# ScalarE's turn in a prompt attention loop: a block's output moved ahead of the second exponential and of the wide copy

## The chip, the cores and the metric

The kernel runs on one core of a Trainium2 chip. The metric is device time in microseconds (us), the median of the runs shown. The engines named below are TensorE (PE; its weight loads are PEld), VectorE (DVE), ScalarE (ACT), GpSimd (POOL) and SyncE (SP).

## The reference, cut to what matters

The program is a two-layer encoder step over 1024 prompt frames and 8 x 16 sample frames. Layer 1 holds the differential attention, and the change lies in its prompt part: 8 heads, 8 tiles of 128 queries, keys visible up to the query's chunk of 64.

```python
s = einsum('bqhjd,bkhjd->bhjqk', q, k_all) * (DA_DH ** -0.5)      # j = 0, 1: two maps of one head
p = softmax(where(mask, s + bias, -inf), axis=-1)
a = p[:, :, 0] - lam * p[:, :, 1]
o = einsum('bhqk,bkhe->bqhe', a, v_all)
...
o = rmsnorm(o, g_head) * (1.0 - lam_init)
```

## The kernel before

Everything before and behind the prompt attention (projections, the recurrent mixer, both feed-forward parts, the sample attention) is left as it is. The prompt attention is a loop of 64 steps, written out in Python, one for each pair of a query tile i = n // 8 and a head h = n % 8. A step has (i + 1) * 128 keys, so it grows with i. Steps 0 to 31 (i = 0 to 3) have at most 512 keys and are called narrow here. Steps 32 to 63 (i = 4 to 7) have 640 to 1024 keys and are called wide: their probabilities, transposed, don't fit into the one PSUM bank that is there for them (bank 6) and go through it in two parts.

What happens to step n, with the line of each instruction:

- PE `scores(n)` (L1055) makes two maps of scores in PSUM.
- DVE `maximum(n, 0)` and `maximum(n, 1)` (L1321) add the bias, negate, and find the row's extreme; they write to SBUF.
- ACT `exps(n, 0)` and `exps(n, 1)` (L1210) are the exponentials, each with its row sum.
- DVE `combine(n)` (L1331, L1333, L1336) subtracts map 1 from map 0.
- PE `turn(n, False)` (L1085) transposes the first four key tiles into bank 6. ACT `copies(n)` (L1218) copies them to the tile PTS. For a wide step PE `turn(n, True)` (L1085 too) transposes the rest into the same bank, and ACT `copies_wide(n)` (L1223) copies them.
- PE `values(n)` (L1101) multiplies with the values and writes to bank 7.
- ACT `outs(n)` (L1231 and L1232) takes the output out of bank 7, scaled, and squares it for the norm; `a_ev` is its semaphore.

After every head 5 and head 7 from i = 1 on (14 times in the loop, and twice behind it) PE also transposes four finished and normed heads of the query tile before (`out_half`, L1067) through bank 7, and DVE copies them out (L1341, semaphore `o_cp`). `values` of that turn waits for this copy. Once for each query tile POOL norms eight outputs (`normed`, L1013 to L1018).

Each engine does its work in an order written out by hand, and waits for semaphores in that order. PE in its turn n does `scores(n + 1)`, `out_half` if there is one, `turn(n - 1, False)`, `values(n - 2)`, `turn(n - 1, True)`. DVE in its turn n does `maximum(n, 0)`, the copy of an `out_half` if there is one, `maximum(n, 1)`, `combine(n - 1)`. ACT's turn is the one that is printed below. These waits of PE touch the change:

```python
def out_half(c):   ...  pe.wait_ge(o_cp, c)         # called behind pe.wait_ge(a_ev, n - 2)
def turn(n, second):
    ... second:  pe.wait_ge(a_cp, n + 1)
    ... first:   pe.wait_ge(a_c, n + 1); pe.wait_ge(a_cp, n); pe.wait_ge(a_cpb, wides(n - 1))
def values(n, outs_turned):
    pe.wait_ge(a_cp, n + 1); pe.wait_ge(a_cpb, wides(n)); pe.wait_ge(a_ev, n); pe.wait_ge(o_cp, outs_turned)
```

`combine(n)` waits for both exponentials of n, and for `a_ev` of three steps back. `a_c`, `a_cp` and `a_cpb` are counted up by `combine`, `copies` and `copies_wide`.

Of the kernel before, what the change touches and what calls it, by code (L numbers as in the profile page):

```python
# [140 lines left out]
def build(nc, x_prompt, x_sample, state_C, state_n, state_m, cache_k, cache_v, norm_g, mlstm_w_in,  # L141
# [4 lines left out]
    with ctx, nc.allow_non_contiguous_dma(reason="a few gates, stabilisers and tables of rows"):  # L146
# [248 lines left out]
        def tile(i):  # L395
            return slice(i * P, (i + 1) * P)
# [523 lines left out]
        def head_tile(n):  # L920
            return n % DH, n // DH
# [6 lines left out]
        def wide(n):  # L928

            return n >= 4 * DH  # L930

        def wides(n):

            return max(n - 4 * DH + 1, 0)
# [6 lines left out]
        def stat(n, c, w=1):  # L941
            return ST[:, 12 * (n % 2) + c:12 * (n % 2) + c + w, n // 2 % 2]

        def probs(n, j):
            return P1[n % 2] if j else P0[n % 3]
# [259 lines left out]
        def attention_act(act):  # L1205
            def exps(n, j):
                w = (n // DH + 1) * P
                p = probs(n, j)
                act.wait_ge(a_m[j], n + 1)
                act.activation(p[:, 0:w], p[:, 0:w], ACT.Exp, bias=stat(n, 4 + j), scale=-1.0, accum_out=stat(n, 6 + j))  # L1210
                act.drain().then_inc(a_e[j], 1)

            def copies(n):
                nk = min(n // DH + 1, 4)
                act.wait_ge(a_pt, n + 1)
                if n >= 2:
                    act.wait_ge(a_o, n - 1)
                act.activation(PTS[n % 2][:, 0:nk, :].rearrange("p k q -> p (k q)"), PS[:, 6, 0:nk * P], ACT.Copy).then_inc(a_cp, 1)  # L1218

            def copies_wide(n):  # L1220
                nk = n // DH + 1
                act.wait_ge(a_ptb, wides(n))
                act.activation(PTS[n % 2][:, 4:nk, :].rearrange("p k q -> p (k q)"), PS[:, 6, 0:(nk - 4) * P], ACT.Copy).then_inc(a_cpb, 1)  # L1223

            def outs(n):
                h, i = head_tile(n)
                act.wait_ge(a_o, n + 1)
                if h == 0 and i >= 2:
                    act.wait_ge(a_rstd, i - 1)

                act.activation(F1[:, h, tile(i)], PS[:, 7, 0:P], ACT.Copy, scale=stat(n, 8))  # L1231
                act.activation(JNK[:, :], PS[:, 7, 0:P], ACT.Square, scale=stat(n, 8),  # L1232
                               accum_out=SSQ[:, i % 2, h:h + 1])
                act.drain().then_inc(a_ev, 1)

            act.wait_ge(nsv_sent, VSTORED)
            act.wait_ge(w_split, U0["out_a"] + 3)
            act.wait_ge(lam_dve, 1)
            act.activation(LAM[:, 2:4], LAM[:, 0:2], ACT.Exp).then_inc(lam_act, 1)
            exps(0, 0)  # L1240
            for n in range(NI + 3):
                if n < NI:
                    exps(n, 1)
                if 2 <= n < NI + 2 and wide(n - 2):
                    copies_wide(n - 2)
                if n >= 3:
                    outs(n - 3)
                if 1 <= n <= NI:
                    copies(n - 1)
                if n + 1 < NI:  # L1250
                    exps(n + 1, 0)
            act.wait_ge(a_o, NI)

            def s_keys(m):
                act.wait_ge(s_kt, m + 1)
                if m:
                    act.wait_ge(s_sc, m)
                act.activation(KTS[:, 0:2, :], PS[:, 0:2, :], ACT.Copy).then_inc(s_kta, 1)

            s_keys(0)  # L1260
            for m in range(NM):
                act.wait_ge(s_m_, m + 1)
                if m:
                    act.wait_ge(s_pt, m)
                act.activation(PSM[:, :], PS[:, 4:6, :].rearrange("p b c -> p (b c)")[:, 0:PAST + SL], ACT.Exp,
                               bias=stat(m, 4), accum_out=stat(m, 6))
                act.drain().then_inc(s_e, 1)
                if m + 1 < NM:
                    s_keys(m + 1)
                act.wait_ge(s_pt, m + 1)  # L1270
                if m:
                    act.wait_ge(s_o, m)
                act.activation(PTC[:, :, :], PS[:, 6, :].rearrange("p (t r) -> p t r", t=4), ACT.Copy).then_inc(s_pta, 1)
            act.wait_ge(s_od, NM)
            act.activation(SQS[:, :].rearrange("p (h t) -> p h t", h=DH), F1[:, :, SEQ:T], ACT.Square).then_inc(e_sq, 1)
            act.wait_ge(e_sum, 1)
            act.activation(RSS[:, :], PS[:, 0:2, :].rearrange("p b c -> p (b c)"), ACT.Ln, bias=EPSC[:, 0:1],
                           scale=1.0 / P)
            act.drain()
            act.activation(RSS[:, :], RSS[:, :], ACT.Exp, scale=-0.5).then_inc(e_rt, 1)  # L1280
# [600 lines left out]
        def _(act):  # L1881
# [192 lines left out]
            values("k_a", NSA, kp, ks, UNITS["v_m"], True)  # L2074
            values("v_a", NSA, vp, vs, UNITS["v_m"] + UNITS["k_a"], True)
            attention_act(act)
            high_plain(act, high, "a")
            act.wait_ge(x_split, 6 * KT)
# [254 lines left out]
```

## Time and profile before

| what | value |
|---|---|
| median of 3 runs | 3312.23 us (3311.97 to 3322.31) |
| profiled execution, its own time | 3314.61 us |
| profiled execution, span | 3312.7 us |
| busy share PE, PEld, DVE, ACT, POOL | 93%, 89%, 38%, 21%, 29% |
| prompt attention, about | 1940 to 2204 us of the span |

The span is the time from the first to the last instruction in the trace, 1.9 us less than the execution's own time. Busy shares are means over stages with different limits, so the prompt attention is to be read from its own stretch.

### The profile page before, as it was taken

To read this page: it belongs to the slowest core of one execution; us is meant where nothing else is said; L and a number is where in the kernel's file an instruction comes from. 1 tells how busy PE (TensorE), PEld (TensorE's weight loads), DVE (VectorE), ACT (ScalarE), POOL (GpSimd) and SP (SyncE) were. 2 spreads that over 40 slices of the span, in tenths; PEclk is the share of its full clock that TensorE was granted. 3 is DMA by queue.
4 is the path that set the end of the run, shared out by engine and by line. 5 is a ranking of instruction groups with operands and counts; after the bars stand their busy time and mean duration, and the time that the engine had idled before them with its cause. 6 is when DMAs were issued, how large, how long until landed. Compare 5 with 4: busy or idle time off the path is not lost.

```text
span 3312.7 us, 45400 instructions
## 1 busy us (share of the span) xinstructions
PE 3094.8 (93%) x18477; PEld 2933.6 (89%) x18477; DVE 1244.5 (38%) x1551; ACT 708.6 (21%) x1212; POOL 951.1 (29%) x509
## 2 busy tenths in 40 slices
PE   6999988889999999998899978878989999999998
PEld 6999877879999999998799955656969999999998
DVE  4100254343333333334431047855253333333335
ACT  4111343241000000002210047744140000000003
POOL 2333100323333333333232322110433333333331
PEclk8999887999999999999999979999989999999999
DMA  4122301301111111111212321037211111111111
GB/s 156 39 80 60 96 29 36 114 26 45 39 43 44 38 44 40 42 44 38 78 47 83 92 79 39 14 114 256 96 30 40 45 38 44 41 41 44 38 45 64
DMA packets 237697, 200.92 MB, mean 61 GB/s; under 512 B 8545, under 2 KB 202494, under 8 KB 237074
## 3 DMA queue, kind: packets, MB, share of 16 engines
q1 hardware_dynamic: 194402, 147.93, 14.3%
q10 hardware_dynamic: 43184, 51.46, 4.6%
q8 instruction: 76, 1.25, 0.2%
q14 instruction: 35, 0.29, 0.0%
HBM read 166.30 MB, written 33.06 MB: 60 GB/s over the span
## 4 chain that ended last, share of the span: by engine, by line
PE 84%; DVE 7%; ACT 3%; issue 3%; ACTq 1%; DMA 1%; DVEq 1%; POOL 0%; POOLq 0%; SPq 0%
PE PS L1664 24%; PE PS L1668 24%; PE PS L1670 24%; PE PS L1101 1%; DVE XLO L2125 1%; DVE P L1321 1%; PE PS L1055 1%; PE PS L1135 1%; DVE F L2132 1%; PE PS L523 1%; PE PS L1760 1%; DVE F L2136 1%; PE PS L500 1%; PE PS L1085 1%; ACT P L1210 1%
## 5 line engine op out<-in xcount | busy, mean ns | idle before, releaser
L1664 PE MATMUL PS<-XHI,WHI 128*128 128x384 f32 x3672 | 850.0, 339 | 77.5 <-DVE XLO L2125 44.7
L1602 POOL TENSOR_TENSOR WHI<-WRAW,ZERO 128x1024 fp32r<-128x1024 f32 x197 | 373.5, 1896 | 1792.5 <-PE PS L1664 1738.2
L1668 PE MATMUL PS<-XLO,WHI 128*128 128x384 f32 x3672 | 841.0, 337 | 0.0
L1670 PE MATMUL PS<-XHI,WLO 128*128 128x384 f32 x3672 | 840.5, 336 | 0.0
L1664 PEld LDWEIGHTS PS<-XHI,WHI 128*128 128x128 f32 x3672 | 655.9, 190 | 98.9 <-issue 64.3
L1668 PEld LDWEIGHTS PS<-XLO,WHI 128*128 128x128 f32 x3672 | 661.1, 189 | 0.0
L1670 PEld LDWEIGHTS PS<-XHI,WLO 128*128 128x128 f32 x3672 | 661.0, 190 | 0.0
L1604 POOL TENSOR_TENSOR WLO<-WRAW,WHI 128x1024 fp32r<-128x1024 f32 x197 | 489.7, 2486 | 30.4 <-issue 6.9
L2203 DVE TENSOR_TENSOR F<-F,PS 128x1152 f32<-128x1152 f32 x176 | 238.2, 1354 | 278.3 <-PE PS L1670 278.3
L1988 ACT ACTIVATE HHI<-HF 128x1152 fp32r<-128x1152 f32 x44 | 51.4, 1169 | 990.4 <-DVEq L2184 990.4
L1664 PE MATMUL PS<-HHI,WHI 128*128 128x384 f32 x1056 | 244.2, 339 | 5.3 <-DVE HLO L2186 5.3
L1668 PE MATMUL PS<-HLO,WHI 128*128 128x384 f32 x1056 | 244.1, 339 | 0.0
L1670 PE MATMUL PS<-HHI,WLO 128*128 128x384 f32 x1056 | 243.9, 339 | 0.0
L2183 DVE TENSOR_TENSOR HF<-PS,SG 128x1152 f32<-128x1152 f32 x44 | 59.7, 1357 | 367.8 <-PE PS L1670 367.4
L1664 PEld LDWEIGHTS PS<-HHI,WHI 128*128 128x128 f32 x1056 | 190.6, 189 | 6.3 <-DVE HLO L2186 5.9
L1670 PEld LDWEIGHTS PS<-HHI,WLO 128*128 128x128 f32 x1056 | 191.4, 189 | 0.0
L1668 PEld LDWEIGHTS PS<-HLO,WHI 128*128 128x128 f32 x1056 | 190.8, 189 | 0.0
L2171 DVE TENSOR_TENSOR SG<-PS,RS 128x1152 f32<-128x1152 f32 x44 | 59.7, 1358 | 301.9 <-PE PS L1670 278.5
L2186 DVE TENSOR_TENSOR HLO<-HF,HHI 128x1152 fp32r<-128x1152 f32 x44 | 138.3, 3144 | 56.4 <-ACT HHI L1988 56.4
L1983 ACT ACTIVATE SG<-SG 128x1152 f32<-128x1152 f32 x44 | 51.4, 1168 | 472.5 <-DVEq L2172 472.2
L2177 DVE TENSOR_TENSOR SG<-SG,RS 128x1152 f32<-128x1152 f32 x44 | 103.3, 2348 | 31.3 <-ACTq L1984 31.3
L1321 DVE CUSTOM_DVE_ANT_0 P<-PS,BROW 128x128 f32<-128x128 f32 (+7 forms) x128 | 96.7, 755 | 27.0 <-PE PS L1055 14.2
(301 smaller groups left out, 2456.6 us busy)
## 6 DMA issues: line engine op xcount, KB each, us to landing
WRAW<-in_ffn_w_in_dram SPq DMA_DIRECT2D x88, 512.0 KB, 3.8
WRAW<-in_ffn_w_out_dram SPq DMA_DIRECT2D x44, 512.0 KB, 3.6
KC<-in_cache_k_dram SPq DMA_DIRECT2D x16, 1024.0 KB, 10.4
VC<-in_cache_v_dram SPq DMA_DIRECT2D x16, 1024.0 KB, 6.9
WRAW<-in_mlstm_w_in_dram SPq DMA_DIRECT2D x24, 512.0 KB, 3.9
xs_scratch<-F ACTq DMA_DIRECT2D x2, 4608.0 KB, 12.7
F<-xs_scratch ACTq DMA_DIRECT2D x2, 4608.0 KB, 13.9
WRAW<-in_kv_w_dram SPq DMA_DIRECT2D x16, 512.0 KB, 3.9
```

The lines of the kernel that those rows point to most:

```text
L1321: dve.tensor_tensor_reduce(probs(n, j)[:, 0:w], sflat(n, j, w), BROW[n % 2][:, SEQ - w:], -1.0, 3e38, ALU.add, ALU.min, stat(n, 4 + j))
L1602: pool.tensor_tensor(WHI[par][:, :, :], WRAW[par][:, :, :], bc(bc(ZERO[:, 0], KT), P), ALU.add)
L1604: pool.tensor_tensor(WLO[par][:, :, :], WRAW[par][:, :, :], WHI[par][:, :, :].bitcast(F32), ALU.subtract).then_inc(w_split, 1)
L1664: mm = pe.matmul(out[:, c, :], wh, rhs_hi[:, chunk(c)], start=first, stop=False)
L1668: pe.matmul(out[:, c, :], wh, rhs_lo[:, chunk(c)], start=False, stop=False)
L1670: mm = pe.matmul(out[:, c, :], wl, rhs_hi[:, chunk(c)], start=False, stop=last)
L1983: act.activation(SG[:, :, :], SG[:, :, :], ACT.Silu)
L2171: dve.tensor_tensor(SG[:, :, :], G(o), rs, ALU.mult).then_inc(group_free[o % 2], 1)
L2177: dve.tensor_tensor(SG[:, :, :], SG[:, :, :], RS[:, :].rearrange("p (c t) -> p c t", c=NC), ALU.mult)
L2183: dve.tensor_tensor(HF[:, :, :], G(o), SG[:, :, :], ALU.mult).then_inc(group_free[o % 2], 1)
L2186: dve.tensor_tensor(HLO[:, t, :].rearrange("p (c t) -> p c t", c=NC), HF[:, :, :], HHI[:, t, :].rearrange("p (c t) -> p c t", c=NC).bitcas ...
L2203: dve.tensor_tensor(f, f, G(o), ALU.add).then_inc(group_free[o % 2], 1)
```

## The change

In ACT's turn n, `outs(n - 3)` moves from behind `exps(n, 1)` and `copies_wide(n - 2)` to the front of the turn. No instruction is added or taken away, no wait is changed, and no other engine's order is touched.

```diff
             exps(0, 0)
             for n in range(NI + 3):
+                if n >= 3:
+                    outs(n - 3)
                 if n < NI:
                     exps(n, 1)
                 if 2 <= n < NI + 2 and wide(n - 2):
                     copies_wide(n - 2)
-                if n >= 3:
-                    outs(n - 3)
                 if 1 <= n <= NI:
                     copies(n - 1)
                 if n + 1 < NI:
                     exps(n + 1, 0)
```

## Rows read from the trace of the kernel before

**Rows 1.** Windows: us; busy us and (instructions) by engine; clock granted; DMA share, GB/s.

```profile
1988.30:2014.00 25.70, 19.67 (x113) 11.77 (x114) 18.95 (x58) 20.49 (x64) 7.21 (x11) 1.00 0.13 42
...
2043.00:2075.50 32.50, 27.73 (x191) 19.40 (x190) 25.18 (x58) 26.17 (x73) 7.28 (x11) 1.00 0.11 34
```

**Rows 2.** Waits of PE, 1938 to 2200: us in total, times, longest us.

```profile
PE PS L1085 <- DVE P L1336: 12.7, 20, 1.5
PE PS L1067 <- ACTq L1234: 12.4, 14, 2.7
...
PE PS L1085 <- ACT PTS L1223: 1.8, 3, 0.8
```

**Rows 3.** Timeline of one wide step (i = 4): start, us, engine, line [idle before].

```profile
2046.55 0.60 ACT L1218 ACTIVATE PTS<-PS 128x512 f32<-128x512 f32 x1 [0.20 <-PE PS L1085]
...
2046.63 1.35 PE L1101 MATMUL PS<-VP,PTS 128*128 128x128 f32 x10
...
2048.06 0.83 ACT L1210 ACTIVATE P<-P,ST 128x640 f32<-128x640 f32 x1
...
2048.80 0.18 ACT L1210 ACTIVATION_READ_ACCUMULATOR P<-P,ST 128x1 f32 x1
...
2049.08 0.28 ACT L1223 ACTIVATE PTS<-PS 128x128 f32<-128x128 f32 x1
2049.25 0.36 ACT L1231 ACTIVATE F<-PS,ST 128x128 f32<-128x128 f32 x1
...
2049.50 0.63 PE L1085 MATMUL PS<-CST,P 128*128 128x128 f32 x4
...
2049.75 0.21 ACT L1232 ACTIVATION_READ_ACCUMULATOR LQ<-PS,ST 128x1 f32 x1
2050.16 0.60 ACT L1218 ACTIVATE PTS<-PS 128x512 f32<-128x512 f32 x1 [0.20 <-PE PS L1085]
```

**Rows 4.** Timeline of ACT: copies at the borders of blocks, and the next one.

```profile
2014.02 0.60 ACT L1218 ACTIVATE PTS<-PS 128x512 f32<-128x512 f32 x1 [0.54 <-PE PS L1085]
2017.20 0.60 ACT L1218 ACTIVATE PTS<-PS 128x512 f32<-128x512 f32 x1 [0.15 <-PE PS L1085]
...
2042.94 0.60 ACT L1218 ACTIVATE PTS<-PS 128x512 f32<-128x512 f32 x1 [0.54 <-PE PS L1085]
...
2075.45 0.60 ACT L1218 ACTIVATE PTS<-PS 128x512 f32<-128x512 f32 x1 [0.45 <-PE PS L1085]
2079.38 0.60 ACT L1218 ACTIVATE PTS<-PS 128x512 f32<-128x512 f32 x1 [0.20 <-PE PS L1085]
...
2112.63 0.60 ACT L1218 ACTIVATE PTS<-PS 128x512 f32<-128x512 f32 x1 [0.38 <-PE PS L1085]
2116.91 0.60 ACT L1218 ACTIVATE PTS<-PS 128x512 f32<-128x512 f32 x1 [0.23 <-PE PS L1085]
...
2164.41 0.60 ACT L1218 ACTIVATE PTS<-PS 128x512 f32<-128x512 f32 x1 [1.36 <-PE PS L1085]
2169.14 0.60 ACT L1218 ACTIVATE PTS<-PS 128x512 f32<-128x512 f32 x1 [0.27 <-PE PS L1085]
...
2186.91 0.60 ACT L1218 ACTIVATE PTS<-PS 128x512 f32<-128x512 f32 x1 [1.21 <-PE PS L1085]
```

**Rows 5.** Timeline of a turn with an out_half (i = 6), in which values waits.

```profile
2132.53 0.60 ACT L1218 ACTIVATE PTS<-PS 128x512 f32<-128x512 f32 x1 [1.20 <-PE PS L1085]
...
2133.23 1.80 PE L1101 MATMUL PS<-VP,PTS 128*128 128x128 f32 x14 [0.73 <-ACT PTS L1218]
...
2134.25 1.04 ACT L1210 ACTIVATE P<-P,ST 128x896 f32<-128x896 f32 x1
```

**Rows 6.** Timeline of DVE and POOL: combine alone, and beside POOL's norm.

```profile
2077.53 1.02 DVE L1336 SCALAR_TENSOR_TENSOR P<-P,ST,P 128x768 f32<-128x768 f32 x1
...
2081.43 1.90 POOL L1018 TENSOR_TENSOR F<-F,RSTD 128x1024 f32<-128x1024 f32 x1 [0.16 <-issue]
2081.47 2.68 DVE L1336 SCALAR_TENSOR_TENSOR P<-P,ST,P 128x768 f32<-128x768 f32 x1
```

## The prediction

> **What bounds the stretch now.** The change touches 260 of 3313 us, so I read that stretch alone, and began with its windows. In the narrow block i = 2 PE is busy 19.7 of 25.7 us and ACT 20.5; in the wide block i = 4 PE 27.7 and ACT 26.2 of 32.5, both at the full clock of 2.4 GHz (granted 1.00) [rows 1]. No engine is full, so what sets a step is a loop through several of them, and the shares don't say which.
>
> The table of waits names the candidates [rows 2]. PE waits 12.7 us (20 times) for DVE's combine before a transpose, 12.4 us (14 times) before an out_half for ACT's outs, and only 1.8 us (3 times) for the wide copy. The 14 waits are exactly the 14 turns with an out_half. The change aims at them, whatever else it does: outs is what a_ev counts.
>
> The timeline of one wide step then shows what the table of waits hides [rows 3]. The reader is to follow five events in a ring:
> - copies starts at 2046.55; the second exponential starts at 2048.06, 1.51 later (a first one lies between);
> - the wide copy starts at 2049.08, 1.02 after that, and ends at 2049.36;
> - the next first transpose needs bank 6 back, so it waits for that copy: it starts at 2049.50, 0.14 after the copy's end;
> - the next copies starts at 2050.16, 0.66 after the transpose.
>
> The sum is 1.51 + 1.02 + 0.42 + 0.66 = 3.61, which is the step (2046.55 to 2050.16). Outs is not in the ring: it runs from 2049.25 to 2049.96 while PE transposes, and is over 0.20 us before the next copies. It is covered. The wait for the wide copy looks small in the table only because the combine is ready at about the same moment; an idle time is put down to whoever came last.
>
> **What the change does, part by part.** It adds no work. It moves three ACT instructions with a drain, of 0.71 us (2049.25 to 2049.75 + 0.21); behind a drain the next instruction begins 0.10 later (the accumulator read ends at 2048.98, the wide copy begins at 2049.08) [rows 3]. So outs in front of an exponential costs ACT 0.81.
>
> *Wide steps, the ring.* In the new order the ring is copies, exponential, outs, exponential, wide copy, transpose, copies. Outs is now in it, and what covered it, PE's transpose, is left with nothing beside it on ACT: the copies that follows outs in the old order now follows the wide copy and must wait for that transpose. Each ordinary wide step is 0.81 longer. The shortest ones before are 3.61 for i = 4 [rows 3], 2079.38 - 2075.45 = 3.93 for i = 5, and 2169.14 - 2164.41 = 4.73 for i = 7 [rows 4]; for i = 6 I take 4.28, close to the middle of the last two (4.33). New: 4.42, 4.74, 5.09 and 5.54.
>
> Before, 30 wide steps (from the copies of step 32 to that of step 62) took 2186.91 - 2042.94 = 143.97 [rows 4], 4.80 each, well over those shortest ones, because of out_half turns (ACT idles 1.20 before copies, not 0.20) and of POOL's norm. New, if nothing else is in the way: 8 x (4.42 + 4.74 + 5.09) + 6 x 5.54 = 147.2, and 3 x 0.4 because the last exponentials of a block already have the next width: 148.4. That is +4.4. In this sum the old stalls are gone. For the out_halfs the reason is that outs ends an exponential and a wide copy (about 1.4 us) before the transpose could start, so the 0.66 of an out_half fits in between.
>
> *What is late next.* An out_half still delays values: it needs bank 7, which the DVE copy must leave first, and that copy sits behind a maximum. In the trace, in such a turn, values starts 0.70 after copies and ends at 2135.03, but the second exponential starts at 2134.25 [rows 5]. There outs would stand now, and would wait 0.78 with the second exponential behind it. For the ordinary step the same reading gives no wait: values ends at 2047.98 and the second exponential began at 2048.06 [rows 3], a margin of only 0.08. I take 0.1, 0.35, 0.9 and 1.2 us for each of the out_half turns of i = 4, 5, 6 and 7 (the number of matmuls in values grows, and for i = 7 PE's own work is near the new step), two of each and one for i = 7: 0.2 + 0.7 + 1.8 + 1.2 = +3.9. Bounds: 0, and 7 x 1.2 = 8.4.
>
> *Wide steps, POOL's norm.* A combine that takes 1.02 alone takes 2.68 when it meets the norm's multiply on POOL, 1.90 long [rows 6]. Before, it sits in the step. Now DVE has 4.74 - 3.94 = 0.80 of slack per step (3.94 from combine to combine, 2077.53 to 2081.47), so the 1.66 is taken up within about two steps, and I count nothing; without that cover it is 0.9 for each of four norms, 3.6. The Trainium skill (SBUF — State Buffer, SBUF: two separate sides) says that a GpSimd instruction and a VectorE one with two SBUF inputs exclude each other for the whole instruction. This trace agrees with that, 2.68 against 1.02; the rule by itself would keep the 1.66 in each of the four blocks, and the sum would then be up to 6.6 higher, if the slack did not exist.
>
> *Narrow steps.* There is no wide copy, and so no such ring. ACT is full in an ordinary one: 2017.20 - 2014.02 = 3.18 from copies to copies at i = 3, with 0.15 idle, against 2042.94 - 2014.02 = 28.92 for the eight of that block [rows 4]. At 3.18 (and 0.3 for the wider last ones) the block would be 25.7, so at most 3.2 is to be had, and some 9 us over the three blocks with out_halfs. The order does not change ACT's total. What falls away is the wait of the out_half for outs, about 1.0 for each of six; what comes is outs waiting for values in the same turns, as above, and DVE is nearly as full as ACT (it must also fit in the copy of 0.75). I take -2, a third of the 6 x 1.0; bounds -7 and +1.
>
> *Tail.* The last steps have no scores and no first exponentials; a wide copy is later by outs in two steps, while the last values no longer waits for outs behind the wide copy. I take -1, bounds -3 and +1. What follows the loop (norm, two out_halfs, sample attention) only shifts. The SP transfers that the loop releases land in tiles that are read behind it.
>
> **Sum.** +4.4 + 3.9 - 2 - 1 = +5.3 us. Span 3312.7 + 5.3 = 3318.0; that execution 3314.6 + 5.3 = 3319.9. The median of the runs is 2.4 below the profiled execution, so the median becomes 3312.2 + 5.3 = 3317.5 us.
>
> **Rivals.**
> - *A, the wide copy has room (faster).* If the transpose really waits for the combine and not for the wide copy, delaying that copy costs nothing and PE's 12.4 us at the out_halfs come back: 3312.2 - 12.4 = 3300. For it: 12.7 us of waits against 1.8 [rows 2]. Against it: the ring adds up to the step to 0.01, so the copy has no room. It decides if the wide copy had 0.81 of slack in most wide steps. 0.12.
> - *B, outs waits for values in every wide step (slower).* The margin is 0.08 [rows 3]. If values is later by half of what the out_half turn shows (0.78), each of the 23 ordinary wide steps loses 0.4: +9.2, so 3312.2 + 5.3 + 9.2 = 3327. It decides when values comes later than 0.1 behind copies. Against it: DVE and PE have more slack in the new order, so nothing should delay values there. 0.14.
> - *C, nothing happens.* If ACT is simply full, as in the narrow steps, its total counts and the order doesn't: 3312. For it: ACT's 26.2 of 32.5 us busy at i = 4 with drains on top [rows 1]. Against it: the copies before a transpose's end must be waited for, and that wait has no more work in it. 0.10.
>
> **How the numbers follow.** My forecast has 0.64: 3317.5, with its own range of 3308 to 3324 from the bounds above (low: no waits at values, narrow -7: 5.3 - 3.9 - 5 = -3.6; high: 8.4 for 3.9, narrow 0, a little of the norms: +11.8). No more than 2 in 10 may lie outside, so A and the far part of B stay out: 3307 to 3325. About 0.3% (9.9 us) is what a measurement of this kernel tells from no change. Slower by more takes B and the upper end of my range, 0.14 + 0.08 = 0.22; faster by more takes A, 0.11; within it 0.67.
>
> **What would show it.** After, ordinary wide steps should be 4.4, 4.7, 5.1 and 5.5 from copies to copies. PE's wait for ACTq at L1067 should be nearly gone. PE should wait for the wide copy (L1085 from L1223) some 15 us or more where it was 1.8. ACT should wait before L1231 for PE's L1101, in the out_half turns alone. The time from the copies of step 32 to that of step 62 should be near 152, and the part before step 32 shorter by about 2. My forecast is wrong if the wide steps keep their length (A, C), if L1231 waits in ordinary turns (B), or if the granted clock falls in this stretch: PE will be less busy in the wide blocks, though in the narrow block of i = 2, with PE busy 77% of the time, it was granted 1.00 [rows 1].

## The result, and the profile after

The changed kernel takes 3323.68 us (median of 10 runs, 3320.02 to 3326.36) against 3315.28 us (median of 10, 3311.97 to 3322.31): +8.4 us, ratio 1.0025 with a 95% interval of [1.0016, 1.0034]. So it is slower, by less than the 0.3% that counted as a difference. The forecast was +5.3 us. As an absolute time it was 3317.5, 6.2 too low; 3.1 of that is the kernel before, whose median is 3315.28 over 10 runs where the forecast started from 3312.23 over 3.

The span of the profiled execution is 3323.5 us, 10.8 us longer than before, but not all of that comes from the change. The loop can be cut out of either trace: from the first copies (L1218) to the last outs (L1231). These are timeline rows of ACT in the changed kernel (start, us): the copies of steps 0, 32 and 62, and the last outs.

```profile
1953.14 0.28 ACT L1218 ACTIVATE PTS<-PS 128x128 f32<-128x128 f32 x1 [1.02 <-PE PS L1085]
...
2048.51 0.60 ACT L1218 ACTIVATE PTS<-PS 128x512 f32<-128x512 f32 x1 [0.52 <-PE PS L1085]
...
2201.50 0.60 ACT L1218 ACTIVATE PTS<-PS 128x512 f32<-128x512 f32 x1 [1.24 <-PE PS L1085]
...
2212.09 0.37 ACT L1231 ACTIVATE F<-PS,ST 128x128 f32<-128x128 f32 x1 [2.16 <-PE PS L1101]
```

And these are the two ends of the loop in the kernel before; the copies of its steps 32 and 62 are in [rows 4].

```profile
1946.55 0.28 ACT L1218 ACTIVATE PTS<-PS 128x128 f32<-128x128 f32 x1 [1.03 <-PE PS L1085]
...
2199.02 0.37 ACT L1231 ACTIVATE F<-PS,ST 128x128 f32<-128x128 f32 x1 [2.49 <-PE PS L1101]
```

The differences of these starts give the parts of the loop (us):

| part of the loop | before | after | change | forecast |
|---|---|---|---|---|
| narrow (copies 0 to copies 32) | 96.39 | 95.37 | -1.0 | -2 |
| wide (copies 32 to copies 62) | 143.97 | 152.99 | +9.0 | +8.3 |
| tail (copies 62 to last outs) | 12.11 | 10.59 | -1.5 | -1 |
| loop | 252.47 | 258.95 | +6.5 | +5.3 |

The other 4.3 us of the span lie where no instruction changed: the loop starts 6.6 us later, and what follows it is 2.3 shorter. In the kernels below the loop starts anywhere from 1947.1 to 1953.2, so I compare loops, and use medians for the total. A loop that is 6.5 us longer is 0.20% of the time, inside the interval of the ratio.

**TensorE's clock.** The forecast named a fall of the granted clock in this stretch as a sign that it was wrong, so it has to be looked at. In the narrow part the mean is 0.87 in both traces. In the wide part it is 1.00, until near the loop's end it falls once in each trace. These are the windows in which it fell, in the kernel before and in the changed one (us, busy us by engine, granted clock, DMA share), and the one instruction of `values` that lies in it:

```profile
2186.91:2191.00 4.09, 3.63 (x19) 3.66 (x20) 1.89 (x4) 0.60 (x1) 0.00 (x0) 0.58 0.00 0
2200.50:2204.00 3.50, 3.50 (x18) 3.50 (x19) 1.19 (x1) 0.60 (x1) 0.00 (x0) 0.52 0.00 0
...
2187.37 3.50 PE L1101 MATMUL PS<-VP,PTS 128*128 128x128 f32 x16 [0.50 <-DVE F L1341]
2201.26 3.20 PE L1101 MATMUL PS<-VP,PTS 128*128 128x128 f32 x16
```

In those windows the granted clock is mostly at the lower of its two levels, 1.2 GHz. In the 3 us before, PE was busy for 1.09 us (before) and 1.11 us (changed). `values` took 3.50 and 3.20 us where it takes 1.95 a few steps earlier. The cost is nearly the same in both loops, an estimate of 1.6 us from these durations, so the +6.5 stands. But it does not fall in the same part: before, it is all in the tail; in the changed kernel the transposes of step 62 ran slowly too (1.05 us where they take 0.63), ahead of the last copies of the wide part. The kernels e4 and e9 below have the same order in the wide steps and a granted clock of 1.00 to the end of the loop: their last wide step takes 5.39 where the changed kernel has 5.82, their wide parts 152.6 and 152.5, and their tails 9.4. So about 0.4 of the +9.0 is the clock's, and the order's own share is +8.6.

The wide step after. These are timeline rows of the changed kernel, the same ring as in [rows 3], one step of i = 4:

```profile
2052.94 0.60 ACT L1218 ACTIVATE PTS<-PS 128x512 f32<-128x512 f32 x1 [0.81 <-PE PS L1085]
2053.44 0.82 ACT L1210 ACTIVATE P<-P,ST 128x640 f32<-128x640 f32 x1
...
2054.51 0.37 ACT L1231 ACTIVATE F<-PS,ST 128x128 f32<-128x128 f32 x1 [0.16 <-issue]
...
2055.32 0.83 ACT L1210 ACTIVATE P<-P,ST 128x640 f32<-128x640 f32 x1
...
2056.35 0.28 ACT L1223 ACTIVATE PTS<-PS 128x128 f32<-128x128 f32 x1
...
2056.77 0.63 PE L1085 MATMUL PS<-CST,P 128*128 128x128 f32 x4 [1.35 <-ACT PTS L1223]
...
2057.43 0.60 ACT L1218 ACTIVATE PTS<-PS 128x512 f32<-128x512 f32 x1 [0.81 <-PE PS L1085]
```

Outs starts at 2054.51 and the second exponential at 2055.32: 0.81. The step shown takes 4.49 (2052.94 to 2057.43); the ordinary ones beside it take 4.43. From the wide copy's start to copies it is 1.08, as before (2049.08 to 2050.16), but ACT now idles in 0.81 of it where it idled 0.20. The work that stood beside PE's transpose no longer stands there: outs has lost its cover.

The waits, from 1938 to 2212 us (us in total, times, longest), of PE and then of ACT:

```profile
PE PS L1085 <- ACT PTS L1223: 26.2, 29, 1.5
PE PS L1085 <- DVE P L1336: 12.9, 14, 2.7
...
PE PS L1067 <- ACTq L1234: 4.1, 7, 1.1
...
ACT F L1231 <- PE PS L1101: 11.7, 15, 2.4
```

PE's wait for the wide copy is 26.2 us where it was 1.8, and the wait at the out_halfs 4.1 where it was 12.4 [rows 2]. ACT's wait for values (L1231 from L1101) is of a new kind: before, there was one such wait, at the very end (2.49, above).

### The profile page after: what moved, and what is told of

The parts are those of the page before. It is cut to its first block, busy times and chain, and to the rows that moved or that the text cites. A ratio compares the mean times of both kernels' runs of the same rounds, so it can differ in the third digit from the quotient of the medians.

```text
span 3323.5 us, 45400 instructions
## 1 busy us (share of the span) xinstructions
PE 3096.0 (93%) x18477; PEld 2937.5 (88%) x18477; DVE 1246.7 (38%) x1551; ACT 711.3 (21%) x1212; POOL 953.0 (29%) x509
## 4 chain that ended last, share of the span: by engine, by line
PE 84%; DVE 6%; ACT 4%; issue 3%; ACTq 1%; DMA 1%; DVEq 1%; POOL 0%; POOLq 0%; SPq 0%
PE PS L1664 24%; PE PS L1668 24%; PE PS L1670 24%; DVE XLO L2125 1%; PE PS L1101 1%; ACT P L1210 1%; DVE F L2132 1%; PE PS L1135 1%; DVE F L2136 1%; PE PS L1085 1%; PE PS L523 1%; PE PS L500 1%; ACTq L1211 1%; PE PS L1760 1%; PE PS L1055 1%
## 5 line engine op out<-in xcount | busy, mean ns | idle before, releaser
L1664 PE MATMUL PS<-HHI,WHI 128*128 128x384 f32 x1056 | 244.5, 340 | 5.3 <-DVE HLO L2186 5.3
L1670 PE MATMUL PS<-HHI,WLO 128*128 128x384 f32 x1056 | 243.8, 339 | 0.0
L1321 DVE CUSTOM_DVE_ANT_0 P<-PS,BROW 128x128 f32<-128x128 f32 (+7 forms) x128 | 96.7, 755 | 35.6 <-PE PS L1055 22.7
## 6 DMA issues: line engine op xcount, KB each, us to landing
xs_scratch<-F ACTq DMA_DIRECT2D x2, 4608.0 KB, 12.7
```

The costliest lines, as they stand in the source:

```text
L1321: dve.tensor_tensor_reduce(probs(n, j)[:, 0:w], sflat(n, j, w), BROW[n % 2][:, SEQ - w:], -1.0, 3e38, ALU.add, ALU.min, stat(n, 4 + j))
L1664: mm = pe.matmul(out[:, c, :], wh, rhs_hi[:, chunk(c)], start=first, stop=False)
L1670: mm = pe.matmul(out[:, c, :], wl, rhs_hi[:, chunk(c)], start=False, stop=last)
```

## The experiments

The same four numbers for every kernel, taken from its own trace in the same way. "Total" is the difference of the medians of its call, with the ratio and its interval; a single run is marked. The diffs are against the kernel before; e2 and e9 have the changed order on top of the diff shown.

| kernel | narrow | wide | tail | loop | total |
|---|---|---|---|---|---|
| before | 96.4 | 144.0 | 12.1 | 252.5 | |
| changed | 95.4 | 153.0 | 10.6 | 259.0 | +8.4, 1.0025 [1.0016, 1.0034] |
| e1 outs between | 96.4 | 150.6 | 11.4 | 258.4 | +8.7, 1.0025 [1.0014, 1.0036] |
| e2 new order, no square | 95.4 | 144.6 | 8.7 | 248.6 | -3.4 (one run) |
| e3 old order, no square | 96.4 | 142.2 | 10.2 | 248.8 | -2.4 (one run) |
| e4 new order, wide only | 96.4 | 152.6 | 9.4 | 258.4 | +9.8, 1.0031 [1.0019, 1.0042] |
| e5 new order, narrow only | 95.5 | 144.0 | 12.3 | 251.7 | -2.8, 0.9997 [0.9988, 1.0006] |
| e6 wide copy first | 96.4 | 146.9 | 12.1 | 255.4 | +2.8, 1.0009 [1.0000, 1.0018] |
| e7 wide copy, then outs first | 95.4 | 140.1 | 10.3 | 245.8 | -4.3, 0.9989 [0.9979, 0.9998] |
| e8 outs first where waited for | 92.9 | 141.9 | 9.7 | 244.5 | -7.0, 0.9981 [0.9972, 0.9991] |
| e9 new order, no norm multiply | 92.4 | 152.5 | 9.4 | 254.2 | +5.5 (one run) |
| e10 old order, no norm multiply | 96.4 | 141.2 | 11.6 | 249.1 | -6.2 (one run) |
| e11 e8, and the wide copy first there | 92.9 | 140.8 | 10.1 | 243.8 | -6.9, 0.9978 [0.9969, 0.9987] |
| e12 e11, and DVE's copy ahead of a maximum | 96.7 | 141.9 | 10.2 | 248.8 | -3.1, 0.9992 [0.9982, 1.0001] |

The fall of the clock near the loop's end is in the traces of before, changed, e1, e3, e5, e6 and e10, and not in those of e2, e4, e7, e8, e9, e11 and e12. Where it is missing, tail and loop are shorter by about 1.6 us for that reason alone (estimated above), so the wide and narrow columns are the ones to compare. In e3 it reaches back into the last wide step (granted 0.88).

### e1: is it the ring, or the late exponential?

```diff
                 if n < NI:
                     exps(n, 1)
+                if n >= 3:
+                    outs(n - 3)
                 if 2 <= n < NI + 2 and wide(n - 2):
                     copies_wide(n - 2)
-                if n >= 3:
-                    outs(n - 3)
```

> Outs stands between the second exponential and the wide copy, in all steps. Ring theory (outs costs a wide step wherever it lies between two copies on the way to the wide copy): ordinary wide steps as long as in the changed kernel, 4.42 / 4.75 / 5.07 / 5.4 us for i = 4 to 7, but outs no longer waits for values, so the 30 wide steps take about 150 us (before 144.0, changed 153.0); narrow steps as before; total +4 to +6 us. Rival (the loss comes from the second exponential being late for the combine): the exponential stands where it stood, so the wide steps take 144 us and the total is as before.

Measured: wide 150.6, loop +6.0, total +8.7. Ordinary steps are 4.43, 4.75, 5.07 and 5.39 us. Copies and the next copies at i = 4, ACT's timeline of e1, with outs behind the second exponential:

```profile
2052.56 0.60 ACT L1218 ACTIVATE PTS<-PS 128x512 f32<-128x512 f32 x1 [0.81 <-PE PS L1085]
...
2054.06 0.83 ACT L1210 ACTIVATE P<-P,ST 128x640 f32<-128x640 f32 x1
...
2055.09 0.37 ACT L1231 ACTIVATE F<-PS,ST 128x128 f32<-128x128 f32 x1
...
2055.90 0.28 ACT L1223 ACTIVATE PTS<-PS 128x128 f32<-128x128 f32 x1
2056.99 0.60 ACT L1218 ACTIVATE PTS<-PS 128x512 f32<-128x512 f32 x1 [0.81 <-PE PS L1085]
```

The second exponential is back in its old place (1.50 behind copies), and the step is 4.43 all the same. The rival theory is refuted: what costs is outs ahead of the wide copy, wherever it is there. The 2.4 us between 153.0 and 150.6 are for the greater part outs' waits for values, which e1 doesn't have in these steps, less what its later out_halfs cost. The total came out above the expected +4 to +6, with the loop at its upper edge; the interval of the ratio is about 3.6 us to either side.

### e2 and e3: the same work taken out of either order

Both leave out the square and its row sum in the wide steps, so that the norm's sums there are old ones.

```diff
+                if i < 4:
-                act.activation(JNK[:, :], PS[:, 7, 0:P], ACT.Square, scale=stat(n, 8),
-                               accum_out=SSQ[:, i % 2, h:h + 1])
+                    act.activation(JNK[:, :], PS[:, 7, 0:P], ACT.Square, scale=stat(n, 8),
+                                   accum_out=SSQ[:, i % 2, h:h + 1])
```

> The changed order; for query tiles 4 to 7 outs leaves out the square and its row sum, so that the norm's sums there are old ones. Outs then costs ACT 0.46 instead of 0.81 us. Ring theory: outs is in the ring, each ordinary wide step is 0.35 shorter, the 30 wide steps 9 to 11 us shorter than the changed kernel's 153.0, about 143. Rival (only ACT's total counts): the same here, but also in the next run.

> The order before; the same square left out for query tiles 4 to 7. Ring theory: outs was hidden beside the transpose, ordinary wide steps stay at 3.61 / 3.93 / 4.3 / 4.7; only the out_half turns gain 0.35 each, so the 30 wide steps take about 141 (before 144.0). Rival (only ACT's total counts): 9 to 11 us shorter, 134.

Copies and the next copies at i = 4, ACT's timeline of e2 (the changed order):

```profile
2053.58 0.60 ACT L1218 ACTIVATE PTS<-PS 128x512 f32<-128x512 f32 x1 [0.81 <-PE PS L1085]
...
2057.66 0.60 ACT L1218 ACTIVATE PTS<-PS 128x512 f32<-128x512 f32 x1 [0.81 <-PE PS L1085]
```

and of e3 (the order before):

```profile
2047.88 0.60 ACT L1218 ACTIVATE PTS<-PS 128x512 f32<-128x512 f32 x1 [0.20 <-PE PS L1085]
...
2051.49 0.60 ACT L1218 ACTIVATE PTS<-PS 128x512 f32<-128x512 f32 x1 [0.55 <-PE PS L1085]
```

In the new order the step falls from 4.43 to 4.08, by the whole 0.35. In the old one it stays at 3.61, and the 0.35 turns into idle time (0.20 to 0.55). The 30 wide steps lose 8.4 us in the new order (8.0 against e4, whose clock did not fall either) and 1.8 in the old one, where e3's slow clock hides some tenths. That shows where outs stands: in an ordinary step the same 0.35 us is worth all or nothing. It also settles rival C: ACT's total is not what bounds. The wide parts came out 1.6 and 1.2 above what I expected; in e2 outs' waits for values grew as outs got shorter, which is part of it.

### e4 and e5: the change in one half only

```diff
             for n in range(NI + 3):
+                late = n < 34            # e4; e5 has n >= 34
+                if n >= 3 and not late:
+                    outs(n - 3)
                 ...
-                if n >= 3:
+                if n >= 3 and late:
                     outs(n - 3)
```

> Outs comes first only in turns 34 and up (those with a wide copy); narrow turns as before. Forecast's split: the 30 wide steps take 153 as in the changed kernel, the steps before that as before (96.4 from the copies of step 0 to that of step 32, changed 95.4); total +7 to +9 us, some 1 us worse than the change. Rival (the change's loss has nothing to do with the wide copy): about half of it is gone.

> Outs comes first only in turns below 34. Forecast: the 32 narrow steps 1 to 2 us shorter than before (95.4 against 96.4), the wide ones as before (144.0); total -1 to -2 us, hardly to be told from no change. Rival (in narrow steps the earlier output is worth the whole wait of the out_half, 6 x 1.0): -5 us or more.

Measured: e4's wide part is 152.6 and its narrow part 96.4; e5's are 144.0 and 95.5. The two halves don't touch each other, and the loss is all in the wide one. e4's total of +9.8 lies just above the expected +7 to +9 and can't be told from it. e5's total can't be told from no change: the difference of its medians is -2.8, but its ratio says -1.0.

### e6: the wide copy first

```diff
+                if 2 <= n < NI + 2 and wide(n - 2):
+                    copies_wide(n - 2)
                 if n < NI:
                     exps(n, 1)
-                if 2 <= n < NI + 2 and wide(n - 2):
-                    copies_wide(n - 2)
                 if n >= 3:
                     outs(n - 3)
```

> The wide copy goes to the front of the turn; outs stays behind the second exponential, in its old place. Ring theory: the ring is now copies, exponential, wide copy, transpose, and is shorter by an exponential, so ACT's own total, DVE or PE set the step; ordinary wide steps 0 to 0.2 shorter than before, but out_half turns still wait for outs behind the exponential: 30 wide steps 141 to 144. Rival (the wide copy never was what bound): 144 or more.

This expectation failed: 146.9, longer than before, total +2.8 (an interval that reaches down to no change). The waits from 1938 to 2210 us, of PE and then of ACT, show what came in:

```profile
PE PS L1067 <- ACTq L1234: 12.4, 14, 2.7
...
PE PS L1101 <- ACTq L1234: 9.2, 24, 1.5
...
PE PS L1085 <- ACT PTS L1223: 0.8, 1, 0.8
...
ACT PTS L1223 <- PE PS L1085: 20.1, 26, 4.0
```

PE no longer waits for the wide copy (0.8), as the ring theory says. But ACT now waits for the second transpose in front of that copy (20.1 us, 26 times; before 6.0, 3 times), with the exponential and outs behind it, and outs is then late: PE waits for it in front of values (9.2 us, 24 times; before 5.7, 13 times). One ring was opened and another closed.

### e7: the wide copy, then outs, then the exponential

```diff
+                if 2 <= n < NI + 2 and wide(n - 2):
+                    copies_wide(n - 2)
+                if n >= 3:
+                    outs(n - 3)
                 if n < NI:
                     exps(n, 1)
-                if 2 <= n < NI + 2 and wide(n - 2):
-                    copies_wide(n - 2)
-                if n >= 3:
-                    outs(n - 3)
```

> The turn starts with the wide copy and then outs, both ahead of the second exponential. Ring theory: outs is out of the ring again (the transpose starts behind the wide copy and the exponential covers it), and out_half gets its output early; the new wait of outs for values in out_half turns (about 0.9 each) stays: 30 wide steps 138 to 142 us, total -3 to -6 us. Rival (outs ahead of the second exponential costs in itself): 150 or more.

Measured 140.1, total -4.3. Outs is ahead of the second exponential here as in the change, and the wide steps are 13 us shorter than the change's. So outs early is good; what was wrong with it was the wide copy behind it. Wide part and total are in the expected ranges.

### e8: outs first only in the 14 turns in which PE waits for it

```diff
             for n in range(NI + 3):
+                early = n >= 3 and n < NI and out_turn(n) is not None
+                if early:
+                    outs(n - 3)
                 ...
-                if n >= 3:
+                if n >= 3 and not early:
                     outs(n - 3)
```

> Outs comes first only in the 14 turns in which PE has an out_half; in the others it stays in its old place. Ring theory: only 8 wide turns pay 0.81 and each wins back about 1.0 of the out_half's wait, and the outs that would have waited for values is that of the next turn, in its old place: 30 wide steps 140 to 143, narrow 1 to 3 shorter, total -2 to -5 us. Rival: no gain, because the out_half's wait goes over to the copies of its own turn.

Measured: narrow 92.9 (3.5 shorter), wide 141.9, loop -8.0, total -7.0, ratio 0.9981 [0.9972, 0.9991]. The steps that hold an out_half turn go from 3.81 to 3.00 (i = 2) and from 4.23 to 3.36 and 3.39 (i = 3), while in the wide blocks the 0.81 is paid for, 4.63 to 4.43 (i = 4). The step behind them gives a part back, 3.39 where it was 3.08 (i = 2), 3.60 and 4.04 where it was 3.28 and 3.50 (i = 3). It pays less than in the change, since its outs is in its old place, behind the exponential, and hardly waits for values (one wait of 0.18). Narrow part and total came out better than expected (1 to 3 shorter, -2 to -5).

Not all of it is the order's. Of the 2.1 us that the wide steps win, 1.5 are in the block of i = 5, and they are the norm's: one step takes 3.99 where it took 5.51. Rows of DVE and POOL there, to be read beside [rows 6]:

```profile
2080.14 1.02 DVE L1339 SCALAR_TENSOR_TENSOR P<-P,ST,P 128x768 f32<-128x768 f32 x1
...
2080.20 2.72 POOL L1018 TENSOR_TENSOR F<-F,RSTD 128x1024 f32<-128x1024 f32 x1 [0.16 <-issue]
```

The same two instructions meet, but now the combine takes 1.02 and POOL's multiply is the one that gets longer, and nothing waits for that: without the multiply the step takes 3.98 (e10). Which of the two is held up changed with a shift of 0.1 us between their starts, so those 1.5 us are luck; the 3.5 of the narrow steps are not, as e10 shows that the norm costs nothing there in the old order and e8's steps at the norm are as they were (2.92 and 3.24).

### e9 and e10: POOL's norm, in either order

Both leave out the multiply, so that the prompt's outputs are not normed.

```diff
-                pool.tensor_tensor(o, o, bc(RSTD[:, i % 2, :], P), ALU.mult).then_inc(a_on, 1)
-                pool.drain()
+                pool.drain().then_inc(a_on, 1)
```

> The changed order; POOL leaves out the multiply of the eight outputs by their norm (L1018), so that the prompt's outputs are not normed. My forecast counted the norm at nothing in the wide steps of the new order (DVE has slack), and at nothing new in the narrow ones. By the changed kernel's trace the narrow steps 17 to 18 and 25 to 26 have 4.54 and 4.40 us where 2.93 and 3.24 stood before: if that is the norm meeting the combine, the 32 narrow steps fall from 95.4 to about 92.6; the 30 wide steps stay at 152 to 153. Rival (the long steps are outs waiting for values): narrow stays at 95.4.

> The order before, with the same multiply left out. If the norm sits in the wide steps of the old order (5.51, 5.91 and 6.07 where the neighbours have 3.93, 4.28 and 4.85), the 30 wide steps fall from 144.0 to about 139.5, and the narrow ones stay at 96.4. Rival (the norm's multiply is hidden there too): 144.

In the changed kernel one narrow step takes 4.54 us where it took 2.93. The timeline of DVE and POOL there:

```profile
1997.77 1.96 DVE L1333 SCALAR_TENSOR_TENSOR ST<-ST,LAM 128x1 f32<-128x1 f32 x1
1997.81 1.90 POOL L1018 TENSOR_TENSOR F<-F,RSTD 128x1024 f32<-128x1024 f32 x1 [0.16 <-issue]
```

An instruction on one column, 0.22 in the median, takes 1.96 beside POOL's multiply, which starts 0.04 after it. Without that multiply the changed kernel's narrow part is 92.4, 3.0 shorter, and both long steps are gone (2.93 and 3.24). In the order before, the narrow part doesn't change at all (96.36 against 96.39): there the multiply fell between two such instructions. In the wide part it is the other way round: 2.8 us in the old order (I had expected 4.5), and in the new one nothing. The changed kernel's 153.0 against e9's 152.5 seems to say 0.5, but 0.4 of that is the slow clock in its last step; e4, with the multiply and with the clock at 1.00, has 152.6.

### e11: both, where waited for

```diff
+                early = n >= 3 and n < NI and out_turn(n) is not None
+                if early:
+                    if wide(n - 2):
+                        copies_wide(n - 2)
+                    outs(n - 3)
                 if n < NI:
                     exps(n, 1)
-                if 2 <= n < NI + 2 and wide(n - 2):
+                if not early and 2 <= n < NI + 2 and wide(n - 2):
                     copies_wide(n - 2)
-                if n >= 3:
+                if n >= 3 and not early:
                     outs(n - 3)
```

> Only in the 14 turns with an out_half the turn starts with the wide copy (where there is one) and then outs, both ahead of the second exponential; all other turns as before. Ring theory: the out_half turn loses the 0.81 that it still paid in the last run, so of the steps 4.43, 4.80, 5.26 and 5.71 each becomes about 3.6, 4.1, 4.5 and 5.1; 30 wide steps about 137, narrow 92.9, total -10 to -13 us, ratio about 0.9965. Rival (another loop takes over at once, PE's own work above all): no shorter than 141.9, total -6 to -8.

Measured: wide 140.8, not 137; total -6.9, 0.9978 [0.9969, 0.9987]. The rival was right on the total, and the kernel can't be told from e8. The first out_half steps of the four wide blocks do fall as expected, to 3.65, 4.07, 4.97 and 5.45, but the steps behind them rise, to 4.29, 4.96, 5.64 and 6.31 (e8: 3.62, 4.28, 5.35, 6.06). PE's wait in front of values for DVE's copy is 12.6 us, where e8 has 7.8.

### e12: DVE takes the out_half out ahead of a maximum

```diff
-                if n < NI:
-                    maximum(n, 0)
                 if 1 <= n <= NI and out_turn(n - 1) is not None:
                     out_half(out_turn(n - 1))
+                if n < NI:
+                    maximum(n, 0)
```

> The last kernel (wide copy and outs first in the out_half turns), and in those turns DVE takes the out_half out of bank 7 ahead of the first maximum instead of behind it. If values' wait for that copy (12.6 us of PE's waits in the last kernel) is what is late next, values starts up to a maximum (0.7 to 1.2 us) earlier, and the step behind each out_half turn (4.29, 4.96, 5.64, 6.31) falls by some 0.3 to 0.5: 30 wide steps 138, total 2 to 4 us shorter than the last kernel. Rival (the maximum that is now behind the copy is late for the combine, and the combine for the transpose): DVE idles while PE transposes, the steps get longer by up to 0.7 each: 30 wide steps 145, as long as before or longer.

Measured: wide 141.9 and narrow 96.7, 3.8 longer than e11's; loop 5.0 longer, total -3.1. The waits of DVE from 1945 to 2195 us:

```profile
DVE F L1346 <- PE PS L1067: 11.2, 14, 1.8
...
DVE P L1326 <- PE PS L1055: 5.6, 14, 0.7
```

DVE (L1346 is L1341 of the other kernels) idles 11.2 us for PE's transposes, with both maxima and the combine behind; in e11 that was 0.6. PE's wait for the copy did fall, to 6.4, and its wait for the combine rose from 11.8 to 18.2. So the rival came true in kind, though not in size (it had 145). But not all of the 3.8 is this wait: the granted clock fell once more in e12's narrow part, from about 1980.8 to 1984.2, and the step that lies in it takes 3.61 where e11 has 2.67; in the blocks of i = 2 and 3 the same step is no longer than e11's. About 0.9 of the 3.8 is the clock's by that.

## Why the forecast was right

**The ring.** This is the part that carried the forecast, and it held. Forecast 4.42, 4.74, 5.09 and 5.54 for an ordinary wide step; the trace after has 4.43, 4.75, 5.07 and 5.40. Only the last is off: the step before that I started from had idle time of its own in it (its second exponential began 0.19 late for a maximum, and ACT idled 0.27 before copies, not 0.20). e1 shows that it is the place ahead of the wide copy that costs, and e2 beside e3 that outs was covered before and is not now.

**What is late next.** I took 3.9 us for outs waiting for values around the out_half turns of the 30 steps. The wait falls in the step behind each out_half, and seven of these lie in the 30 steps. ACT's waits at L1231 there are 0.23, 0.47, 0.71, 0.95, 1.19 and 1.42, the seventh 0.00, and 0.15 in one other turn: 5.1. Rows of one such turn (i = 6), PE, DVE and ACT, show the order of it:

```profile
2142.83 0.66 PE L1067 MATMUL PS<-CST,F 128*128 128x128 f32 x4
...
2144.25 0.75 DVE L1341 TENSOR_SCALAR F<-PS,LAM 128x512 f32<-128x512 f32 x1
2144.41 0.60 ACT L1218 ACTIVATE PTS<-PS 128x512 f32<-128x512 f32 x1 [0.81 <-PE PS L1085]
...
2145.15 1.80 PE L1101 MATMUL PS<-VP,PTS 128*128 128x128 f32 x14 [0.77 <-ACT PTS L1218]
...
2146.99 0.37 ACT L1231 ACTIVATE F<-PS,ST 128x128 f32<-128x128 f32 x1 [0.95 <-PE PS L1101]
```

Values starts when DVE's copy ends at 2145.00, whatever the note in brackets says of L1218, and outs stands 0.95 before its end at 2146.95. Rival B (this wait in ordinary turns as well) did not come: one wait of 0.15.

**The norm.** This is the step that failed: "I count nothing" for the wide steps was right (0.1 of a possible 3.6, by e9 against e4), but I looked for the norm in the wide steps alone. In the narrow ones it costs 3.0, by e9, where it cost nothing before (e10). So the narrow part won about 4.0 at its out_halfs, twice what I took, and gave 3.0 of it back. That my sum for it, -2, was close to the -1.0 measured is two errors against each other. The rule that I cited from the Trainium skill (SBUF — State Buffer, SBUF: two separate sides) covers this case too: the small instruction at L1333 has two SBUF inputs, as combine does. The trace agrees, with 1.96 against 0.22. I had applied it to the large instruction alone.

**The out_half's wait.** I said it would be nearly gone. It is 4.1 us of 12.4, seven times: the six narrow turns (3.7 together, from 1.09 down to 0.20) and the last one (0.43). In the other seven wide turns it is gone, as argued. So in the narrow turns outs still ends after PE has come to it.

**Rivals.** A (the wide copy has room) is refuted by e1 and by the 26.2 us; C by e2 beside e3. The fall of the clock, which I had named as a sign against me, came for 3.4 us in both kernels and cancels in the loop. The table of waits before, with 1.8 us for the wide copy and 12.7 for the combine, would have led the other way; adding up the ring led right.

**The tail.** I took -1, and -1.5 was measured. Without the slow clock it would be 12.1 - 1.6 = 10.5 before and 9.4 after, about -1.1, as an estimate. No run tests my reasons for it.

**The range.** Its upper end was added up carelessly: 8.4 for 3.9 and 0 for -2 already give the +11.8, so nothing of the norms is in it.

**The total.** +6.5 in the loop against +5.3: 0.7 more in the wide steps (0.3 without the clock), 1.0 less won in the narrow ones, 0.5 more won in the tail. The median says +8.4, with an interval of about 3 us to either side, so the forecast of +5.3 lies at its lower edge; whether the 1.9 between loop and median is anything is open.

## What to carry to other kernels

An instruction's place in an in-order queue is free only while something else is being waited for there: before moving it, add up the ring of waits through all engines, for the waits' table names only the last of several that end together. Taking the same small piece of work out of both orders (e2, e3) tells whether it is in the ring. And when an early result is wanted in a few turns only, move it in those: 14 moves gained 7 us (e8, of which 1.5 are the norm's luck), 64 lost 8.

## What the runs showed that I had not expected

- The meeting of one small DVE instruction with POOL's 1.90 us multiply costs up to 1.7 us, and whether they meet hangs on a fraction of a microsecond: a shift of outs by one exponential moved 3.0 us into the narrow part and took 2.7 out of the wide one (e9, e10, e4).
- The instructions ahead of the loop are the same in all kernels, but its start lay between 1946.6 and 1953.2 us in the fourteen traces, so a profile's span alone could have told the changed kernel as 10.8 us slower, where its loop is 6.5 longer.
- A slow stretch of 3.4 us of TensorE's clock near the end of a loop moved 1.2 to 1.6 us between the columns of the table, as much as several of the effects looked for.
